# Fifteen products that nothing reads, behind five loads of the down projection's weights

## The diff under test

Behind the four products of the loads 4 to 8 (counted from 0) TensorE does three more products: stationary `hidden_t[:, 0:64]`, moving `hidden_t[:, 0:512]`, float32, into partitions 0 to 63 of bank 5. Nothing reads what they write. The slot is counted off before them.

```diff
@@ -335,6 +335,7 @@
         DOWN_BANK, FOLD3_BANK = 7, 2
+        SPARE_BANK, AWAKE = 5, (4, 5, 6, 7, 8)
@@ -704,6 +705,10 @@
                                               hidden_t[:, (2 * j + m) * T:(2 * j + m + 1) * T],
                                               slot_cols("down", j, m * D + a * HALF, HALF), start=False, stop=False)
                 mm.then_inc(slot_used, 1)
+                if j in AWAKE:
+                    for _ in range(3):
+                        nc.tensor.matmul(banks[SPARE_BANK][half_rows(0), :], hidden_t[:, 0:T], hidden_t[:, 0:HALF],
+                                         start=True, stop=True)
```

## The computation

```python
h = rms_norm(x, ffn_norm[l])
a, b = jnp.split(h @ w_gate_up[l], 2, axis=-1)
x = x + (jax.nn.silu(a) * b) @ w_down[l]      # w_down: 2816 x 1024, float32
return rms_norm(x, final_norm)
```

## Where the time went without the edit

| | before |
|---|---|
| time, median of 2 runs | 238.5 us (237.19 to 239.81) |
| profiled execution: its own time, span of the slowest core | 236.51 us, 234.6 us |
| spans of the 8 cores | 232.4 to 234.6 us |
| TensorE busy | 192.9 us (82%) |
| DMA moved | 75.23 MB, mean 321 GB/s |

### Its profile

The page is one execution under the profiler, slowest core; times in us unless marked ns, Lnnn a source line. Parts: engine busy times, 40 slices in busy tenths (PEclk is TensorE's granted clock), DMA queues, the critical chain, the costliest instruction groups (busy, mean ns, idle before and its releaser), DMA issues.

```text
span 234.6 us, 2492 instructions; the slowest of 8 cores (232.4 to 234.6 us)
## 1 busy us (share of the span) xinstructions
PE 192.9 (82%) x1005; PEld 97.2 (41%) x1005; DVE 77.5 (33%) x138; ACT 58.8 (25%) x100; POOL 20.3 (9%) x33
## 2 busy tenths in 40 slices
PE   0498899989999999999999889986667666666692
PEld 0376487235547688854453433321112212211131
DVE  0599762875348842044812311010001001000002
ACT  3776004441067924003430010300101001000032
POOL 7479130000000000000000000000000000000000
PEclk9999999999999999999999999999999999999998
DMA  7999999999999999999999999999999999999951
GB/s 199 290 325 325 337 338 346 334 338 335 344 335 341 339 328 327 332 337 344 341 341 331 337 346 342 344 327 365 323 334 330 350 345 334 327 351 317 315 188 46
DMA packets 11851, 75.23 MB, mean 321 GB/s; under 512 B 1328, under 2 KB 1712, under 8 KB 4032
## 3 DMA queue, kind: packets, MB, share of 16 engines
q1 hardware_dynamic: 11840, 75.07, 95.4%
HBM read 74.80 MB, written 0.26 MB: 320 GB/s over the span
## 4 chain that ended last, share of the span: by engine, by line
PE 48%; DMA 41%; DVE 6%; ACT 3%; issue 1%; SPq 0%; DVEq 0%; ACTq 0%
PE bank L437 17%; DMA ring<-in_down 13%; DMA ring<-in_b 13%; DMA ring<-in_a 12%; PE bank L447 6%; PE bank L449 5%; PE bank L450 5%; DVE x_lo L865 3%; DMA ring<-in_v_first 3%; PE bank L703 2%; DVE w_lo L878 2%; PE bank L452 2%; PE bank L451 2%; PE bank L551 2%; PE bank L603 2%; PE bank L711 1%
## 5 line engine op out<-in xcount | busy, mean ns | idle before, releaser
L437 PE MATMUL bank<-ring,h_t 128*64 128x512 f32 (+1 forms) x176 | 38.3, 567 | 13.6 <-DMA ring<-in_b 8.3
L437 PE MATMUL bank<-ring,win_t 128*64 128x512 f32 x128 | 28.6, 596 | 0.0
L437 PEld LDWEIGHTS bank<-ring,h_t 128*64 128x64 f32 x176 | 11.3, 136 | 39.0 <-issue 15.1
L703 PE MATMUL bank<-ring,hidden_t 128*64 128x512 f32 x72 | 17.4, 601 | 9.6 <-DMA ring<-in_down 9.6
L447 PE MATMUL bank<-w_hi,x_hi 128*128 128x512 f32 x32 | 14.2, 442 | 10.6 <-DVE w_lo L878 10.6
L1134 DVE SCALAR_TENSOR_TENSOR hidden<-bank,stat,silu 128x512 f32<-128x512 f32 (+1 forms) x3 | 2.1, 707 | 54.1 <-PE bank L437 54.1
L878 DVE SCALAR_TENSOR_TENSOR w_lo<-ring,x_all,w_hi 128x512 fp32r<-128x512 f32 x16 | 13.9, 892 | 9.7 <-ACT w_hi L741 9.7
L437 PEld LDWEIGHTS bank<-ring,win_t 128*64 128x64 f32 x128 | 8.7, 137 | 16.3 <-issue 16.2
L703 PEld LDWEIGHTS bank<-ring,hidden_t 128*64 128x64 f32 x72 | 5.1, 136 | 21.1 <-issue 18.7
L741 ACT ACTIVATE w_hi<-ring,x_all 128x512 fp32r<-128x512 f32 x16 | 11.2, 718 | 9.4 <-PE bank L450 7.9
L827 ACT ACTIVATE hidden_t<-bank 128x512 f32<-128x512 f32 (+1 forms) x3 | 1.7, 562 | 47.0 <-PE bank L645 47.0
(11 more groups left out here) (181 smaller groups left out, 235.9 us busy)
## 6 DMA issues: line engine op xcount, KB each, us to landing
ring<-in_gate SPq DMA_DIRECT2D x12, 1024.0 KB, 31.8
ring<-in_a SPq DMA_DIRECT2D x8, 1024.0 KB, 27.2
ring<-in_down SPq DMA_DIRECT2D x8, 1024.0 KB, 30.5
ring<-in_b SPq DMA_DIRECT2D x7, 1024.0 KB, 29.9
ring<-in_proj SPq DMA_DIRECT2D x5, 1024.0 KB, 34.5
ring<-in_qcb SPq DMA_DIRECT2D x4, 1024.0 KB, 21.0
ring<-in_cvcc SPq DMA_DIRECT2D x4, 1024.0 KB, 24.5
ring<-in_out SPq DMA_DIRECT2D x4, 1024.0 KB, 35.9
```

The source lines that it names most:

```text
L437: mm = nc.tensor.matmul(banks[bank][half_rows(a), 0:width], lhs(k), slot_cols(what, k // 2, (k % 2 * 2 + a) * width, width), start=k == 0 ...
L703: mm = nc.tensor.matmul(banks[DOWN_BANK][half_rows(a), :], hidden_t[:, (2 * j + m) * T:(2 * j + m + 1) * T], slot_cols("down", j, m * D + ...
```

## A guess before measuring

TensorE, waiting for the last weights' loads, was taken as the bound; spare products exceeding idle time add 8.7 us, giving 247.2 from the median or 245.2 from the profiled execution. Predicted 246.5 us, range 243.8 to 248.6.

## On the chip

Slower: a run takes 3.0% more time than it did.

| | before | after |
|---|---|---|
| time, median | 238.2 us (236.96 to 239.81, 10 runs) | 245.47 us (244.06 to 248.39, 11 runs) |
| ratio of the times, 95% interval | | 1.0305 (1.0269 to 1.0340) |
| profiled execution: its own time, span of the slowest core | 236.51 us, 234.6 us | 246.07 us, 244.3 us |
| TensorE busy on core 0 | 192.9 us | 204.8 us |

The kernel is 7.3 us slower. The page of the profile after, of core 3, its slowest core, shows the same slices as the page before: busy tenths of TensorE, its granted clock, the DMA engines' share and rate, and the chain by engine.

The account below looks back on a forecast made before the run.

Parts of the forecast that it names:

- TensorE waits for loads in the down projection, and the clock is full, so there is nothing to win back: Fifth to eighth load: groups begin 3.16 us apart, four products last 1.94 or 1.76 us, the rest idle at full clock.
- A spare product takes 0.86 us, as it has no partner in the other half: Spare products all go to the first half of the columns and can't pair; three cost 2.58 us a load.
- Idle time pays first, and what is left is added: Three spare products, 2.58 us, exceed the idle time ahead of a load; TensorE falls behind from the fifth load on.
- The loads aren't held up: DMA queue: the last weights' slots are free by then, and loads are counted off ahead of the spare products.
- Behind the ninth load no group waits for data: End of the last weights' loads: no wait for data there, the tenth load taking 1.76 us, the cut pieces 2.14.
- The rival: Spare product costs only 0.46 us; idle time absorbs it up to the eighth load, 2.8 us added; within 2% had 0.12.
- The sum, 8.7 us: Fifth load to last product: the last product ends at 238.6 us where it was 229.9, all on the path.
- The number: Whole kernel: 246.5 us, with 247.2 from the median before and 245.2 from the profiled execution, each plus 8.7; slower 0.87.

## Afterwards

### Why the prediction was right, and where its size was off

The main cause of the slowdown is a line in front of one half of TensorE's columns. The three spare products behind each of five loads (those that the change adds) all write the first half, take 0.86 us each, 2.57 us a load, and the time between two loads has only about 1.2 us free. What doesn't fit is added, as too few waiting loads follow. The kernel took 244.5 us against 237.0 before on one chip; with the middle one of each three moved to the other half it took 240.9.

The forecast was that mechanism, with 8.7 us added and 246.5 us in all; 245.47 was measured. (A group, below, is the four useful products of one load.) The mechanism held. The term that was mis-sized is the sum over the whole stage: it put 8.7 us where 7.3 were measured.

- **TensorE waits for loads in the down projection, and the clock is full, so there is nothing to win back.** Right. The clock was 1.00 on all cores in that stretch in the profile before, and adding products brought no gain in any run.
- **A spare product takes 0.86 us, as it has no partner in the other half.** Right: groups of four useful and three spare products begin 4.29 us apart (forecast 4.34), which is five products of the first half at 0.86; with one spare product in the other half it is four, 3.43 us. As the useful ones write another bank than the spare ones, it is the half that they queue for and not the bank. The Trainium skill, "TensorEngine Tiling (Array Packing)", section "Key Properties", says that tiles operate independently and that different tiles can execute their products in parallel. By that rule the spare products had to be cheap only if they alternated between tiles, and the trace agrees, with 3.43 us for a group against 4.29.
- **Idle time pays first, and what is left is added.** Right. With one spare product behind each of the same five loads the kernel was at most 1.6 us slower (0.4 by the medians, 0.8 by the ratio), with nine behind the first three loads 0.2 us, with nine behind the seventh to ninth 5.0 us.
- **The loads aren't held up.** Right. On core 0 after the change the DMA engines moved 123 GB/s from 225 to 230 us and nothing from 230 to 235, while the last product ended at 236.13: the weights were there first.
- **Behind the ninth load no group waits for data.** Right on the core that it was read from only. In the profile before, five of the eight cores waited for the tenth load, 0.19 to 0.83 us.
- **The rival: a spare product costs only the 0.46 us from the start of an attention score product to the next record, 241.3 us in all.** Wrong. In the profile before, the record at 108.14 us starts while the product of 107.68 still runs, and the next such pair begins only at 108.77, 1.09 us behind the first:

```profile
108.77 1.02 PE L603 MATMUL bank<-k_t,q_diag 128*128 128x512 f32 x2
```

  In a spare product the second record starts 0.43 us behind the first, and the next product's a further 0.43 behind that.
- **The sum, 8.7 us.** Too large; 7.3 us was measured, 7.5 on another chip. About 0.5 us is in small terms along the way: from the fifth group's start to the last product's end the forecast had 26.84 us, and the trace of core 0 has 26.37. Most of that lies behind the ninth group's start, where it had 8.24 us and the trace has 7.96 (228.17 to 236.13). The next part is that the sum was made on one core. On that core, the slowest, the stretch took 18.14 us before, but on the eight cores it took between 17.6 and 19.4, 18.5 on average, since the loads come at uneven times. After the change it is 26.4 on every core that waits for the fifth load. The average core thus loses 7.9 us, not 8.7. What makes 7.3 of the 7.9 no run shows. A likely part is that the slowest core before had late loads: its fifth came at 211.76 us, where the others had theirs at 208.7 to 211.2, and another execution has its late load elsewhere (with the change on another chip the fifth groups began at 208.6 to 210.9).
- **The number.** The 246.5 us lay between two sums, 247.2 (the median of two runs plus 8.7) and 245.2 (the profiled execution plus 8.7). That it came nearer to 245.47 than the first is owed to that choice, and so to luck, and not to the mechanism.

### What to carry to other kernels

Idle time of TensorE between loads is a budget for each gap: work that fits into a gap is free, work that doesn't becomes a debt, and a debt is forgiven only if enough gaps follow it. Ask first what stands behind the place of the added work, then how much it is: nine products cost 0.2 us when they stood behind the first three loads, with five waiting loads behind them, and 5.0 us behind the seventh to ninth, with one. And float32 products of 64 stationary columns go in pairs here: two in different halves took 0.88 us together, two in the same half 0.86 us each, so check where the output's partitions lie before counting products.

### What was not expected of the hardware

The clock can fall in such a stage. With the middle spare product of each three moved to the other half, core 1 of one execution lost it for one group, ahead of its first spare product:

```profile
206.66 1.94 PE L704 MATMUL bank<-ring,hidden_t 128*64 128x512 f32 x8 [1.37 <-DMA ring<-in_down]
210.68 3.63 PE L704 MATMUL bank<-ring,hidden_t 128*64 128x512 f32 x8 [2.09 <-DMA ring<-in_down]
```

and its windows (length, busy time and count of PE, PEld, DVE, ACT and POOL, granted clock, DMA share, GB/s):

```profile
209.00:210.00 1.00, 0.00 (x0) 0.00 (x0) 0.00 (x0) 0.00 (x0) 0.00 (x0) 1.00 0.89 328
...
212.00:213.00 1.00, 1.00 (x4) 0.29 (x2) 0.00 (x0) 0.00 (x0) 0.00 (x0) 0.50 1.00 352
...
215.00:216.00 1.00, 1.00 (x8) 0.47 (x7) 0.00 (x0) 0.00 (x0) 0.00 (x0) 1.00 1.07 369
```

The engine had waited 2.09 us for a late load; then the granted clock was 0.50, 1.2 GHz, and the next four products took 3.63 us instead of 1.94, before it was 2.4 GHz again. No group behind it waited for data, so the 1.7 us was not won back, and this core ended last. In the trace before, core 1 shows the same once, at 175 us in the feed-forward part:

```profile
174.29 2.39 PE L437 MATMUL bank<-ring,h_t 128*64 128x512 f32 x8 [2.07 <-DMA ring<-in_b]
176.61 1.12 PE L645 MATMUL bank<-identity,hidden 128*128 128x128 f32 x4
177.66 3.47 PE L437 MATMUL bank<-ring,h_t 128*64 128x384 f32 x16
```

Here too a wait of about 2 us (2.07) came first. Such a wait doesn't always do it: in an execution of the same kernel on another chip core 0 waited 2.09 us ahead of the group at 202.72 us and kept the full clock. And where it does, it costs only if no load is waited for behind it: with nine spare products behind the seventh to ninth loads, core 4 waited 2.02 us ahead of its fifth load's group,

```profile
215.58 5.35 PE L704 MATMUL bank<-ring,hidden_t 128*64 128x512 f32 x16 [2.02 <-DMA ring<-in_down]
221.18 1.94 PE L704 MATMUL bank<-ring,hidden_t 128*64 128x512 f32 x8 [0.26 <-DMA ring<-in_down]
```

and its next two groups took 5.35 us, at a granted clock of 0.50 from 216 to 218 us. But the seventh group, at 221.18, waited for its load again, so the loss was gone before the first spare product. This core's seventh load came latest, at 221.18 where the others had theirs at 218.5 to 220.7, and that is why it ended last. Spare products behind a load would shorten such a wait. One product a load fitted in for 0.4 to 0.8 us, but no run shows that it gains anything, as in the profile before no core lost the clock between its down loads. Whether a single product behind only those loads that have a waiting load next would pay on average was not tried.
